# A streaming encoder layer on one core: one gate weight block, three query-weight heads and the third tile's rows stay on chip, and tile 1's front work has other slots

### Which function is being tuned?

```python
z = jnp.einsum('btd,dn->btn', xn, w_in)
aq, af, ai, ag, bq, bk, bv, iq, ik, iw = jnp.split(z, SPLIT_POINTS, axis=-1)
...
a_out = (rmsnorm(a_o.astype(x.dtype), a_gnorm) * jax.nn.silu(a_g)).reshape(B, T, A_WIDTH)
mix = jnp.concatenate([a_out, b_o.astype(x.dtype)], axis=-1)
h = x + jnp.einsum('btm,md->btd', mix, w_o)
return h + peer(rmsnorm(h, norm2), p_wq, p_subkeys, p_u, p_v)
...
def peer(xn, wq, subkeys, u, v):      # for each block xb of 128 tokens
    q = jnp.einsum('nd,dk->nk', xb, wq).reshape(P_TOK_BLOCK, P_HEADS, 2, P_DKEY // 2)
    ...                               # eidx: 8 heads x 16 experts of each token, g: their weights
    ue = u[eidx]
    ve = v[eidx]
    act = jax.nn.gelu(jnp.einsum('nd,nhkd->nhk', xb, ue).astype(jnp.float32), approximate=False)
    return jnp.einsum('nhk,nhkd->nd', (g * act).astype(ve.dtype), ve)
```

### Which lines change?

- AG: tile 0's block of gate weights stays in UV (third quarter) and is used for tiles 1 and 2 too; it is not loaded into WR. The first gather of `p_v`, which goes over it, waits for the second gate projection (`gp`, 2) rather than for tile 0's eighth query head.
- P1, the query weights of tile 0's heads 4 to 7, goes to WR's third block and is loaded earlier; B0, B1 and B2 of tiles 1 and 2 are loaded in the order B1, B0, B2, the last behind tile 0's eighth query head.
- The rows of tile 2 stay in XW, and are not loaded a second time.
- Query heads 5, 6 and 7 of tile 1 stay in XW for tile 2; six places for the small blocks of tile 1 rather than five, other places for tile 2.
- The order and the slots of tile 1's projections and attention are other ones; buffers of tile 1 (KP, KPT, PTP, SQB, ROT) have other places.
- The store of tile 0's result is issued behind tile 2's first small loads.

```diff
-FIRST = {"B0": 0, "B1": 1, "B2": 2, "AF": 3, "AQ": 0, "AI": 1, "AG": 2, "O0": 3, "O1": 0, "P0": 1, "P1": 2}
+FIRST = {"B0": 0, "B1": 1, "B2": 2, "AF": 3, "AQ": 0, "AI": 1, "AG": 2, "O0": 3, "O1": 0, "P0": 1, "P1": 4}
-LATER = {"B0": 0, "B1": 1, "B2": 2, "AF": 0, "AI": 1, "AQ": 0, "AG": 1}
+LATER = {"B0": 0, "B1": 1, "B2": 2, "AF": 0, "AQ": 1, "AI": 0}
...
-MIXED = ((4, 5, 6, 7, 0, 1, 2, 3), (0, 1, 2, 3, 4, 5, 6, 7), (4, 5, 6, 7, 0, 1, 2, 3))
-UNITS = [("B0", 1), ("B0", 2), ("B1", 1), ("B1", 2), ("B2", 1), ("B2", 2), ("AF", 0), ("AF", 1), ("AI", 1), ("AI", 2),
-         ("AQ", 0), ("AQ", 1), ("AG", 0), ("AG", 1)]
-UNIT_SLOT = [2, 5, 8, 12, 16, 20, 24, 27, 31, 34, 42, 45, 49, 57]
+MIXED = (4, 5, 6, 7, 0, 1, 2, 3)
+UNITS = [("B0", 1), ("B1", 1), ("B2", 1), ("B2", 2), ("AG", 0), ("AG", 1), ("B0", 2), ("B1", 2), ("AF", 0), ("AF", 1),
+         ("AQ", 0), ("AQ", 1), ("AI", 1), ("AI", 2)]
+UNIT_SLOT = [2, 5, 8, 11, 13, 16, 19, 22, 25, 28, 33, 38, 44, 49]
+SMALL = {1: [("wo", c, s) for c, s in zip(MIXED, (3, 4, 5, 0, 1, 2))] + [("qq", 5, 3), ("qq", 6, 4), ("qq", 7, 5)]
+            + [("wo", MIXED[6], 0), ("wo", MIXED[7], 1), ("qq", 0, 2), ("qq", 1, 0), ("qq", 2, 1), ("qq", 3, 2), ("qq", 4, 0)],
+         2: [("wo", c, n % 5) for n, c in enumerate(MIXED)] + [("qq", h, (8 + h) % 5) for h in range(5)]}
...
-        X = [view(X_, 0, D), view(X_, D, D), view(X_, 0, D)]
         XW = sb("XW", 4 * D)
-        WQ = [view(XW, (2 + k) * D, KC, P) for k in range(2)]
+        X = [view(X_, 0, D), view(X_, D, D), view(XW, 0, D)]
...
-        SMALLS = {1: WQ + [view(WR, at, KC, P) for at in (8192, 9216, 10240)],
-                  2: WQ + [view(WR, at, KC, P) for at in (0, 1024, 2048)]}
+        SMALLS = {1: [view(x, at, KC, P) for x, at in ((WR, 8192), (WR, 9216), (WR, 10240), (XW, D), (XW, 2 * D), (XW, 3 * D))],
+                  2: [view(WR, k * D, KC, P) for k in range(5)]}
...
+            load_first("P1")
             take(sp, ("vp", 0))
             load_first("P0")
-            take(sp, ("gp", 0))
-            load_first("P1")
-
-            sp.wait_ge(mixa_ready, 1)
-            load_later("B0")
             take(sp, ("wo", 0, 0))
             load_later("B1")
             take(sp, ("ke", 0))
+            load_later("B0")
+            take(sp, ("qq", 0, 7))
             load_later("B2")
             take(sp, ("bp", 2, 0))
             load_later("AF")
             take(sp, ("bp", 2, 1))
-            load_later("AI")
+            load_later("AQ")
             store_new(1)
             take(sp, ("fp", 2))
-            load_later("AQ")
+            load_later("AI")
             take(sp, ("vp", 2))
-            load_later("AG")
-            take(sp, ("gp", 2))
-            load_small(0)
-            load_small(1)
+            for k in range(3):
+                load_small(k)
...
-            store_y(0)
-            sp.wait_ge(y_out, 32)
-            sp.dma_start(X[2], a["x"][2 * P:3 * P]).then_inc(h_in, 16)
             take(sp, ("pvs",))
             sp.dma_start(S2.rearrange("p b h n -> p (b h n)"), a["st"]).then_inc(st_in, 16)
-            for k in range(18, 32):
+            for k in range(16, 21):
+                load_small(k)
+            store_y(0)
+            for k in range(21, 29):
                 load_small(k)
...
                 if n == 0:
-                    take(pool, ("qq", 0, 7))
+                    take(pool, ("gp", 2))
                 gather_v(n)
...
             def later_weights(chunk):
+                if chunk == "AG":
+                    return weights("AG")
...
             def small_weights(kind, t, n):
+                if (kind, t, n) not in small_landed:
+                    t = 1
...
                 for n in range(8):
                     yield UNIT_SLOT[n]
                     unit(n)
-                yield 31
+                yield 24
                 keys_queries(1)
-                for n in range(8, 10):
+                yield UNIT_SLOT[8]
+                unit(8)
+                yield 27
+                index_dots(1)
+                for n in range(9, 14):
                     yield UNIT_SLOT[n]
                     unit(n)
-                yield 38
-                index_dots(1)
```

More of the change, by code:

```diff
@@ L93, in product_order @@
     o += [unit_name(*u) for u in UNITS[:8]]
-    o += [("ti", 1), ("tk", 1), ("tq", 1)]
-    o += [unit_name(*u) for u in UNITS[8:10]]
+    o += [("ti", 1), ("tk", 1), ("tq", 1), unit_name(*UNITS[8])]
     o += [("dt", 1, par, g) for par in range(2) for g in range(2)]
-    o += [unit_name(*u) for u in UNITS[10:13]] + [("at", 1), unit_name(*UNITS[13]), ("ot", 1), ("ss", 1)]
-    o += [("lg", 1, kv, g) for kv in range(2) for g in range(2)] + [("ke", 1)]
-    o += [("pt", 1, kv, g) for kv in range(2) for g in range(2)] + [("u", 1), ("pv", 1)]
+    o += [unit_name(*u) for u in UNITS[9:14]] + [("at", 1)]
+    o += [("lg", 1, kv, g) for kv in range(2) for g in range(2)] + [("ot", 1), ("ss", 1)]
+    o += [("pt", 1, kv, g) for kv in range(2) for g in range(2)] + [("pv", 1), ("ke", 1), ("u", 1)]
     o += [("wo", 1, 0), ("wo", 1, 1)]
@@ L238, in trunk_kernel @@
         GNORM = sb("GNORM", 1)
[L239 to L245, removed]
+        SMALLC = sb("SMALL", 304)
+        EBE = view(SMALLC, 208, AH, P // BLK)
+        FIRST_HALF, WHOLE = [[view(SMALLC, 144 + 32 * t + at, AH, NTWO) for t in range(2)] for at in (0, 16)]
+        SINCE = view(SMALLC, 76, AH, NTWO + 1)
+        NM, SUM = SMALLC[:, 96:120], SMALLC[:, 120:144]
+        ZERO = SMALLC[:, 240:304].bitcast(BF16)
         GAIN = view(sb("GAIN", 3 * HD), 0, 3, HD)
@@ L290, in trunk_kernel @@
         WR = sb("WR", 3 * WCOLS)
-        X2E, JUNK, JUNK2 = XW[:, 0:D], WR[:, 5632:6656], XW[:, D:2 * D]
+        JUNK, JUNK2 = WR[:, 5632:6656], XNT2.rearrange("p c n -> p (c n)")
         RSTD1 = [DIAG[:, t, :] for t in range(NT)]
         LBRAW = WR[0:8, 7000:7000 + P]
-        SQB, ROT = [view(WR, at, 12 * HD) for at in (3072, 9216, 7552)], [
-            view(WR, at, 4, NZ, 8) for at in (3840, 9984, 8320)]
+        SQB = [view(x, at, 12 * HD) for x, at in ((WR, 3072), (XW, 3072), (WR, 7552))]
+        ROT = [view(x, at, 4, NZ, 8) for x, at in ((WR, 3840), (XW, 3072), (WR, 8320))]
         KT, LF, CUM = [[view(WR, at, AH, P) for at in ats] for ats in (
@@ L301, in trunk_kernel @@
         KE = view(WR, 5376, 2, AW)
-        KP = [view(WR, at, NTWO, AH, P) for at in (10112, 0)]
-        KP_LAST = [view(WR, at, NTWO, AW + TWO)[:, :, 0:AW].rearrange("p j (h n) -> p h j n", h=AH)[:, :, :, 0:TWO] for at in (10112, 0)]
-        KPT = [XW[:, 3072:3072 + AW], WR[:, 4096:4096 + AW]]
+        KP = [view(WR, at, NTWO, AH, P) for at in (1536, 4096)]
+        KP_LAST = [view(WR, at, NTWO, AW + TWO)[:, :, 0:AW].rearrange("p j (h n) -> p h j n", h=AH)[:, :, :, 0:TWO] for at in (1536, 4096)]
+        KPT = [XW[:, 3072:3072 + AW], WR[:, 6144:6144 + AW]]
         ENDS = view(WR, 7680, AH, P)
@@ L326, in trunk_kernel @@
         x_in = [sem(f"x_in{t}") for t in range(NT)]
-        id_in, cst_in, gains_in, lb_in, gain_in, gn_in, n2_in, sk_in, kts_in, ikts_in, vc_in, vn_in, st_in, h_in = [
+        id_in, cst_in, gains_in, lb_in, gain_in, gn_in, n2_in, sk_in, kts_in, ikts_in, vc_in, vn_in, st_in = [
             sem(n) for n in ("id_in", "cst_in", "gains_in", "lb_in", "gain_in", "gn_in", "n2_in", "sk_in", "kts_in", "ikts_in",
-                             "vc_in", "vn_in", "st_in", "h_in")]
-        w_in_slot = [sem(f"w_slot{s}") for s in range(4)]
+                             "vc_in", "vn_in", "st_in")]
+        w_in_slot = [sem(f"w_slot{s}") for s in range(5)]
         wj_in = [sem(f"wj_in{s}") for s in range(3)]
-        wq_in = [sem(f"wq_in{s}") for s in range(5)]
+        wq_in = [sem(f"wq_in{s}") for s in range(6)]
         wo_used, b0_in = sem("wo_used"), sem("b0_in")
@@ L382, in trunk_kernel @@
             later_landed[chunk] = (s, count[s])
-        small, small_landed, count = [], {}, [0] * 5
+        small, small_landed, before, count = [], {}, {}, [0] * 6
         for t in (1, 2):
-            for n, name in enumerate([("wo", t, c) for c in MIXED[t]] + [("qq", t, h) for h in range(PH)]):
-                count[n % 5] += 16
+            users = {}
+            for kind, n, s in SMALL[t]:
+                name = (kind, t, n)
+                before[name] = users.get(s)
+                users[s] = name
+                count[s] += 16
                 small.append(name)
-                small_landed[name] = (n % 5, count[n % 5])
-        SMALLS = {1: WQ + [view(WR, at, KC, P) for at in (8192, 9216, 10240)],
-                  2: WQ + [view(WR, at, KC, P) for at in (0, 1024, 2048)]}
+                small_landed[name] = (s, count[s])
+        SMALLS = {1: [view(x, at, KC, P) for x, at in ((WR, 8192), (WR, 9216), (WR, 10240), (XW, D), (XW, 2 * D), (XW, 3 * D))],
+                  2: [view(WR, k * D, KC, P) for k in range(5)]}
         @block.sync
@@ L419, in load_small @@
                 kind, t, n = small[k]
```

(164 more changed lines are left out.)

70 lines of the change are left out of this document (30 added, 40 removed).

### Where does the old version spend its time?

The page is one execution under the profiler, slowest core; times in us unless marked ns, Lnnn a source line. Parts: engine busy times, 40 slices in busy tenths (PEclk is TensorE's granted clock), DMA queues, the critical chain, the costliest instruction groups (busy, mean ns, idle before and its releaser), DMA issues. The chain is left out here.

```text
span 1292.9 us, 12276 instructions
## 1 busy us (share of the span) xinstructions
PE 1088.9 (84%) x3391; PEld 534.0 (41%) x3391; DVE 790.0 (61%) x1991; ACT 349.9 (27%) x818; POOL 733.2 (57%) x774
## 2 busy tenths in 40 slices
PE   7999989997969888787889899888878777678888
PEld 4767645654425333233544355332223222223323
DVE  1739885998567497877355666574665545644330
ACT  1625124333133333232122242221221221212111
POOL 0005545666655576666366656666666666666663
PEclk9999989998989999988799999998999999998999
DMA  8957999899999999999799999999999999999997
GB/s 350 374 212 270 403 363 359 306 381 361 403 406 409 402 384 387 353 360 367 287 387 370 409 408 382 357 358 411 403 348 408 361 354 365 360 369 363 380 359 260
DMA packets 126499, 470.28 MB, mean 364 GB/s; under 512 B 14808, under 2 KB 17888, under 8 KB 124128
## 3 DMA queue, kind: packets, MB, share of 16 engines
q0 software_dynamic: 110592, 402.70, 81.5%
q1 hardware_dynamic: 15840, 66.80, 13.3%
HBM read 464.96 MB, written 4.42 MB: 363 GB/s over the span
## 5 line engine op out<-in xcount | busy, mean ns | idle before, releaser
L1876 PE MATMUL PSUM<-UV,DIAG 128*128 128x512 f32 x1536 | 751.3, 625 | 143.3 <-DMA UV<-in_p_v,EIDX 94.3
L1422 DVE CUSTOM_DVE_ANT_0 UV<-UV,PSUM 128x1024 f32<-128x1024 f32 x384 | 461.6, 1218 | 228.2 <-DMA UV<-in_p_u,EIDX 160.2
L553 POOL DMA_INDIRECT UV<-in_p_v,EIDX x384 | 365.1, 951 | 302.5 <-PE PSUM L1876 123.1
L1876 PEld LDWEIGHTS PSUM<-UV,DIAG 128*128 128x128 f32 x1536 | 281.1, 195 | 557.5 <-issue 323.4
L545 POOL DMA_INDIRECT UV<-in_p_u,EIDX x384 | 367.3, 956 | 244.9 <-issue 107.9
L939 ACT ACTIVATE DIAG<-CST,WGT 128x128 f32<-128x128 f32 x384 | 148.2, 399 | 802.1 <-PE PSUM L1876 485.8
L1470 PE MATMUL PSUM<-WR,XW 128*128 128x512 f32 (+1 forms) x128 | 50.6, 554 | 0.1
L1414 DVE TENSOR_TENSOR WGT<-GELU,GATE 128x16 f32<-128x16 f32 (+1 forms) x36 | 6.1, 169 | 72.7 <-issue 48.7
L1479 PE MATMUL PSUM<-XW,WR 128*128 128x256 f32 x192 | 42.9, 380 | 4.5 <-issue 3.5
L1479 PEld LDWEIGHTS PSUM<-XW,WR 128*128 128x128 f32 x192 | 36.4, 190 | 11.7 <-issue 7.0
L1470 PEld LDWEIGHTS PSUM<-WR,XW 128*128 128x128 f32 x128 | 24.2, 190 | 25.3 <-issue 22.7
(11 more groups left out here) (259 smaller groups left out, 823.2 us busy)
## 6 DMA issues: line engine op xcount, KB each, us to landing
UV<-in_p_u,EIDX POOLq DMA_INDIRECT x384
UV<-in_p_v,EIDX POOLq DMA_INDIRECT x384
WR<-in_p_wq SPq DMA_DIRECT2D x10, 512.0 KB
UV<-in_w_o SPq DMA_DIRECT2D x2, 2048.0 KB, 11.8
UV<-in_p_wq SPq DMA_DIRECT2D x2, 2048.0 KB, 8.6
WR<-in_w_B SPq DMA_DIRECT2D x2, 2048.0 KB, 7.7
XW<-in_w_o SPq DMA_DIRECT2D x8, 512.0 KB
WR<-in_w_o SPq DMA_DIRECT2D x8, 512.0 KB
```

What stands on the lines that cost most here:

```text
L553: nc.gpsimd.indirect_dma_start(VBUF[n % RV], None, a["p_v"], bass.IndirectOffsetOnAxis(EIDX[:, n:n + 1], 0)).then_inc(v_got[n % RV], 16)
L1422: v.tensor_tensor_reduce(out=row, in0=row, in1=XNP, scale=1.0, scalar=0.0, op0=ALU.mult, op1=ALU.add, accum_out=DOTS[:, i % 2, s:s + 1]).t ...
L1876: ins = mm(bank[6 + k][:, :], DIAG[:, n % ND, :], VBUF[n % RV][:, k * 512:(k + 1) * 512], start=False, stop=n % SLOTS == SLOTS - 1)
```

### What were the times without the change?

| | before |
|---|---|
| median of 3 runs | 1293.3 us (1288.66 to 1294.5) |
| the profiled execution | 1294.75 us, span 1292.9 us |
| granted TensorE clock, mean | 0.963 |
| TensorE busy | 1088.9 us (84%) |
| VectorE busy | 790.0 us (61%) |
| GpSimd busy | 733.2 us (57%) |
| ScalarE busy | 349.9 us (27%) |
| moved by DMA | 470.28 MB, mean 364 GB/s |
| of it gathers (software queue) | 402.70 MB |
| of it all other loads and stores | 66.80 MB |

### What happened to the run time?

The edit cost 2.6% of the run time.

The changed kernel is slower: 1327.22 us, median of 8 runs (1322.57 to 1331.65), against 1294.38 us before; ratio 1.0257, 95% interval 1.0233 to 1.0281. That is 33 us more, where some 8 us less had been forecast. The profiled execution has a span of 1327.9 us.

The account below looks back on a forecast made before the run. Bound mostly by TensorE to 300 us, then by the transfers: 1293.3 us, minus 10.7 for saved bytes, plus 3 for the late begin, gives 1285.6, rounded to 1285; 8 times in 10 between 1273 and 1298 us.

Parts of the forecast that it names:

- The saved 4.19 MB: Second loads of AG and tile 2's rows, three query heads: 10.7 us less at 392 GB/s, if transfers set the pace.
- the stretch to 300 us belongs to TensorE: From 200 to 300 us TensorE is busy 94.07 us, so it mostly sets the pace there; transfers set the rest.
- The accumulation of the `p_v` rows: First products with p_v rows begin at about 184 us, not 173.09: ninth projection about 7 us, transposes and index products about 4.
- a wait of a few us for the AF weights: At tile 2's first projection: AF asked for near 162 us, landing near 173, when that projection is due.
- the late begin: Gathers stand still some 10 us longer before the p_v products; over half expected back before 300 us, 3 us staying.
- The way to the other side: Idle 10 us not won back, saved bytes paying only half (5 us): 1298 us; no separate chance given.

### Why was the prediction wrong?

Main cause of the 33 us: the new slots of two groups of pieces.

The first is the rotation of tile 2's queries and keys. VectorE did it at its step 129, while TensorE's transposes of them stayed at slot 126; TensorE waited 22.26 us, the ring of gathered rows was not freed, and the transfers fell from 411 to 62 GB/s. With the rotation alone put back to step 123 the ratio to the kernel before fell from 1.0257 to 1.0157, some 13 us, and the wait to 0.27 us; the opposite edit, made to the kernel before, cost it 0.89% by itself. So here the cause is shown from both sides.

The second is the end of tile 1's attention and its output projection. With these put back near their old slots as well the ratio fell to 1.0039, another 15 us. That shows what the slots cost, and not by which way: TensorE's waits there fell from about 28 to 12 us, but the same edit spread the pieces over more steps. The last 0.39% (0.20 to 0.58), in which the other places of buffers and loads are, were not traced to a cause.

- **The saved 4.19 MB would give 10.7 us, at the rate of 300 to 400 us.** This is the term of the sum that failed. With only those bytes taken from the kernel before, the ratio was 0.9996 (0.9976 to 1.0015), at most 3 us by the interval. The largest of the saved blocks, that of the gate weights, had been loaded while TensorE was full (39.01 of 40 us from 200 to 240 us, with it and without), so the rate fell from 338 to 285 GB/s and the time stayed. The prediction had itself read that the stretch to 300 us belongs to TensorE, and still priced the block loaded there at the rate of another stretch. (Its sum, 1285.6, was rounded down to 1285, which changes nothing.)
- **The other new slots had no term.** This is the step that failed on the path, and the larger one: some 28 of the 33 us were put at nothing, without a reason. The prediction took "other slots" as a neutral reordering past the begin, and never set a piece's slot beside the slot of what the piece waits for. The whole diff of the two kernels shows these slots without any trace: the rotation goes to 129 with the transposes still at 126; the softmax's division to 67 with its transposes at 64; the sums with x to 88 and 89 with the transposes of the result at 87 and ScalarE's squares at 85. A slot ahead of its need does not yet say the price: the wait for the softmax went only from 4.35 to 5.09 us, that for the rotation from 1.81 to 22.26 us.
- **The accumulation of the `p_v` rows would begin near 184 us, after a wait of a few us for the AF weights.** Right: 184.76 us, after a wait of 3.47 us ahead of the AF product.
- **Over half of the late begin would be won back before 300 us, 3 us would stay.** The mechanism was right, and the size a little pessimistic. With both groups of slots put back and the begin still late, TensorE was 6.4 us late at the first `p_v` step and 0.2 us late at the step that ends at 297 us in the kernel before. Moving the begin forward by 12 to 15 us gave no gain that can be measured, with tile 1's attention and output projection in the new slots (1.0144 against 1.0157) or near the old ones (1.0025 against 1.0039).
- **The way to the other side was idle time that is not won back, with half of the bytes' worth, at 1298 us.** Wrong kind of loss, and far too small: it looked at the begin and the bytes alone. Its doubt of the bytes was nearer the mark than the sum.

The Trainium skill, Perfetto Trace Analysis, section "Optimizing DMA Performance", under "Optimization Strategies", says: "When the matmul engine is idle waiting for other engines to finish their work, optimize those engines that are blocking the critical path to keep the matmul engine going." The traces here agree that such idle time counts, but the remedy was not a faster VectorE: the rotation's instructions took 1.7 us at the late place and 1.8 us at the old one, and the place alone was worth about 13 us.

### What carries over to other kernels?

Where several engines carry a schedule of numbered slots, put each piece's slot beside the slots of what it needs before looking at bytes: a piece that comes ahead of its need stops its engine, and with it every ring that this engine frees. Then price the wait: here half of 22.77 us was paid. Price saved bytes in the stretch in which they are moved, and only if the transfers are what is waited for there. To learn what a bundle's saving is worth, take the bytes away in the old kernel with nothing else moved.

### What did the runs show of the hardware?

TensorE came back from its long wait at a lower clock. Busy time by stretch of the changed kernel, around TensorE's wait of 22.26 us for the rotation (start:end, length, TensorE, its weight loads, VectorE, ScalarE, GpSimd, granted clock, DMA share, GB/s):

```profile
472.00:484.00 12.00, 0.26 (x1) 0.00 (x0) 4.95 (x13) 0.00 (x0) 7.41 (x8) 0.61 1.03 411
484.00:494.50 10.50, 0.00 (x0) 0.00 (x0) 8.51 (x18) 3.06 (x7) 0.00 (x0) 0.50 0.15 62
494.50:505.00 10.50, 10.48 (x29) 5.96 (x30) 5.63 (x13) 5.19 (x11) 3.72 (x4) 0.81 0.32 101
```

The granted clock was 0.50 with TensorE idle, that is the lower level, 1.2 GHz, and 0.81 on the mean of the 10.5 us after it. The ten transposes behind the wait took 2.40 us, and 1.31 us where there was no wait. The Trainium skill, TensorE: Matmul & The Clock Gate, section "Part 1: The HAM clock gate", says that the gate passes pulses by how busy the array has been of late; the 0.50 after idle time agrees. For the kernel this is a second price of a wait: by an estimate from the last row, 19% of 10.5 us, some 2 us, small beside the some 13 us of the whole. The other thing seen in these rows is that the transfers ran on at 411 GB/s for the first 12 us of the wait and fell to 62 only then. With the rotation moved late in the kernel before it was 10 us at 410 GB/s and then 103, and that edit cost some 11.5 us: in this kernel the transfers go on for some 10 us of such a wait, and what is longer is paid.
